# Down linear of the first feed-forward: one product of full size against seven products of quarter blocks

**Trace summary.** How to read it: one execution, slowest core, us unless ns; L and a number is a source line. 1 busy time by engine, 2 the same in 40 slices (tenths; PEclk the granted TensorE clock), 3 DMA queues, 4 the chain that set the end, 5 groups by cost and what they waited for, 6 DMA issues and landing times.

```text
span 1341.6 us, 17461 instructions
## 1 busy us (share of the span) xinstructions
PE 1327.0 (99%) x6892; PEld 1104.7 (82%) x6892; DVE 826.3 (62%) x1171; ACT 628.6 (47%) x911; POOL 54.7 (4%) x73
## 2 busy tenths in 40 slices
PE   9999999999999999999999999999999999999998
PEld 6787877898888888889888778788898888888886
DVE  5679875785554443235535554444877856666897
ACT  6646768553333333223434555333734333434764
POOL 0000000000001111111000000000000500000000
PEclk9999999999999999999999999999999999999999
DMA  9834412423367676776232111233504625323763
GB/s 375 313 125 150 148 50 85 151 80 141 141 193 194 181 190 174 202 186 168 82 112 76 67 63 67 71 100 120 189 17 176 256 94 142 110 99 114 227 205 132
DMA packets 55152, 193.46 MB, mean 144 GB/s; under 512 B 6368, under 2 KB 8672, under 8 KB 53664
## 3 DMA queue, kind: packets, MB, share of 16 engines
q1 hardware_dynamic: 46448, 156.04, 34.0%
q0 software_dynamic: 8624, 36.31, 10.7%
HBM read 184.46 MB, written 28.05 MB: 158 GB/s over the span
## 4 chain that ended last, share of the span: by engine, by line
PE 93%; DVE 4%; ACT 1%; issue 1%; DMA 0%; SPq 0%; DVEq 0%; ACTq 0%
PE banks L693 25%; PE banks L697 25%; PE banks L694 25%; PE banks L1450 3%; PE banks L1449 3%; PE banks L1448 3%; PE banks L1014 1%; PE banks L857 1%; PE banks L997 1%; PE banks L868 1%; PE banks L860 1%; PE banks L1269 1%; PE banks L1305 1%; DVE w_lo L2092 1%; PE banks L985 1%
## 5 line engine op out<-in xcount | busy, mean ns | idle before, releaser
L693 PE MATMUL banks<-h_hi,w_hi 128*128 128x512 f32 (+1 forms) x1208 | 457.4, 380 | 0.2 <-issue 0.2
L694 PE MATMUL banks<-h_hi,w_lo 128*128 128x512 f32 (+1 forms) x1208 | 453.4, 377 | 0.0
L697 PE MATMUL banks<-h_lo,w_hi 128*128 128x512 f32 (+1 forms) x1208 | 448.9, 377 | 0.2 <-DVE h_lo L2559 0.2
L2092 DVE TENSOR_TENSOR w_lo<-raw_w,w_hi 128x1024 fp32r<-128x1024 f32 (+2 forms) x212 | 248.8, 1179 | 231.0 <-ACT w_hi L1486 230.8
L1486 ACT ACTIVATE w_hi<-raw_w 128x1024 fp32r<-128x1024 f32 (+2 forms) x212 | 211.4, 1003 | 188.5 <-PE banks L697 161.5
L693 PEld LDWEIGHTS banks<-h_hi,w_hi 128*128 128x128 f32 x1208 | 227.3, 188 | 46.3 <-issue 5.6
L694 PEld LDWEIGHTS banks<-h_hi,w_lo 128*128 128x128 f32 x1208 | 227.4, 188 | 40.3
L697 PEld LDWEIGHTS banks<-h_lo,w_hi 128*128 128x128 f32 x1208 | 224.4, 188 | 42.6 <-DVE h_lo L2559 0.5
L693 PE MATMUL banks<-a_hi,w_hi 128*128 128x512 f32 (+1 forms) x198 | 72.5, 366 | 0.0
L694 PE MATMUL banks<-a_hi,w_lo 128*128 128x512 f32 (+1 forms) x198 | 72.4, 365 | 0.0
L697 PE MATMUL banks<-a_lo,w_hi 128*128 128x512 f32 (+1 forms) x198 | 72.3, 365 | 0.0
(11 more groups left out here) (361 smaller groups left out, 1994.3 us busy)
## 6 DMA issues: line engine op xcount, KB each, us to landing
raw_w<-in_w_ffn_up SPq DMA_DIRECT2D x44, 512.0 KB, 4.3
raw_w<-in_w_up SPq DMA_DIRECT2D x44, 512.0 KB, 4.1
down_sums<-in_w_down POOLq DMA_DIRECT2D x40, 512.0 KB, 5.2
raw_w<-down_sums SPq DMA_DIRECT2D x25, 512.0 KB, 4.2
raw_w<-in_ada_rows SPq DMA_DIRECT2D x24, 512.0 KB, 3.8
early<-in_ada_turned SPq DMA_DIRECT2D x8, 1024.0 KB, 17.5
raw_w<-in_w_gates SPq DMA_DIRECT2D x16, 512.0 KB, 3.2
raw_w<-in_w_ffn_down SPq DMA_DIRECT2D x16, 448.0 KB, 4.2
```

The lines of the kernel that those rows point to most:

```text
L693: e.matmul(dst, lhs_hi, rhs_hi, start=first, stop=False)
L694: e.matmul(dst, lhs_lo, rhs_hi, start=False, stop=False)
L697: return e.matmul(dst, lhs_hi, rhs_lo, start=False, stop=last)
L2092: e.tensor_tensor(lo[:, 0:n], raw[:, i % RAW, 0:n], hi[:, 0:n].bitcast(F32), ALU.subtract).then_inc(s_lo, 1)
```

**Timings so far.**

| what | value |
|---|---|
| median of 3 runs | 1344.05 us (1343.03 to 1344.56) |
| the profiled execution | 1342.94 us, its span 1341.6 us |
| TensorE busy | 1327.0 us, 99% of the span |
| VectorE, ScalarE busy | 62%, 47% |
| chain of work that ended last | TensorE 93%, VectorE 4%, ScalarE 1%, issue 1% |
| granted TensorE clock, every one of 40 slices | 0.9 or more of full speed |
| down linear of the first feed-forward, from about | 513.7 to 635 us |
| 380 to 490 us, inside the up linear | DMA engines busy 0.72, 194 GB/s; VectorE 54.78 of 110 us |
| 612 to 655 us, end of the down linear and start of `qk2` | TensorE idle 0.45 us in all |
| landing of one weight tile of the up or down linear | 4.2 to 4.3 us (median) |

**Computes.**

```python
def _conv_ffn(h, w_up, conv_w, conv_b, w_down):
    gate, up = jnp.split(h @ w_up, 2, axis=-1)
    gate = _dwconv(gate, conv_w, conv_b)
    return (jax.nn.silu(gate) * up) @ w_down

# first_block
        h2 = _modulate(_rmsnorm(x, norm2_g[l]), mod_l[3], mod_l[4])
        x = x + mod_l[5] * _conv_ffn(h2, ffn_w_up[l], ffn_conv_w[l], ffn_conv_b[l], ffn_w_down[l])
    return _rmsnorm(x, final_norm_g)

# second_block
        h = rms_norm(x, norm_mix_pre[l])
        proj = h @ w_in[l]
        q, k, v, cb, cc, cx, g_att, g_conv = jnp.split(proj, IN_SPLITS, axis=-1)
...
        x = x + rms_norm(f, norm_ffn_post[l])
```

**Patch.** The down linear becomes seven products, each of 11 weight blocks deep, four output blocks wide and 256 tokens long. Five of them take sums or differences of weight quarters, and all but one take differences of activation blocks. The activations' differences are made by VectorE in the second half of the up linear (first two products) and in the same places, where the rest are split while the earlier products run. The weight sums are made during the up linear by GpSimd's accumulating DMAs in 30 paced steps; the sums for `down2` move behind the start of `qk2`. Each product is added into the residual `x` with the gate, or with the gate's negative. Output halves are finished in the order in which the norm wants them, and the norm's steps stand ahead of the weights in each step of VectorE and ScalarE. The squares for the final norm of the first block move into `qk2`.

```diff
+NEXT_KEPT = 5
+BY_BLOCK = 3
...
-    for o in range(KC):
-        l.block("down", "w_ffn_down", o)
+    l.products("down", "w_down1", "down1_sums")
...
+        DOWN_TARGETS = [((FIRST, (0,), -1),), ((SECOND, (0,), 1), (FIRST, (1,), 1)), ((SECOND, (0,), 1),), ((FIRST, BOTH, 1),),
+                        ((SECOND, BOTH, 1),), ((SECOND, (1,), -1), (FIRST, (1,), 1)), ((FIRST, (1,), 1),)]
+        DOWN_BANKS = [(0, 1), (2, 3), (0, 1), (4, 5), (2, 3), (0, 1), (2, 3, 4, 5)]
+        SQUARE_ORDER = ([*FIRST, *SECOND], [*SECOND, *FIRST])
...
+        def a1_part(p, j, count):
+            first, second = slice(j, j + count), slice(HC + j, HC + j + count)
+            early, late = HALVES
+            return {2: a1[:, first, early], 3: a1[:, second, early], 4: a1[:, first, late], 5: apart[:, first, :], 6: a1[:, second, late]}[p]
...
 # TensorE
-            for o in range(KC - 1):
-                b = (turn + o) % 6
-                linear(W["down"] + 3 * o, 3, b, a_hi, a_lo, (s_a_hi, s_a_lo) if o == 0 else None)
-                freed[b] = (s_x1f, o + 1)
...
+            def down_product(p, j, i):
+
+                (hi, lo), w = kept_at(W["down"] + PER_PRODUCT * p + j // 2)[0], slice(j % 2 * T + i * P, j % 2 * T + (i + 1) * P)
+                b, columns = down_place(p, i)
+                if j == 0 and columns == HALVES[0]:
+                    free(b)
+                opens = j == 0 and columns == HALVES[0] and p != 2
+                dst, high_of, low_of = bank[b][:, columns], a1_hi[:, j, p % 2, :], a1_lo[:, j, p % 2, :]
+                e.matmul(dst, hi[:, w], high_of, start=opens, stop=False, skip_group_check=True)
+                e.matmul(dst, lo[:, w], high_of, start=False, stop=False, skip_group_check=True)
+                return e.matmul(dst, hi[:, w], low_of, start=False, stop=j == HC - 1, skip_group_check=True)
...
+            for n in range(PRODUCTS * PER_PRODUCT - BY_BLOCK):
+                p, part = divmod(n, PER_PRODUCT)
+                e.wait_ge(s_lo, W["down"] + n + 1)
+                for j in range(2 * part, min(2 * part + 2, HC)):
+                    down_inputs(p, j)
+                    for i in range(KC // 2):
+                        done = down_product(p, j, i)
...
 # TensorE, start of qk2
-            for t, b in zip(tiles, places):
-                half_linear(t, b, 1, h_hi, h_lo, at=HALF, ready=(h_three.hi.sem, h_three.lo.sem), need=third_ready, done=s_used)
+            side_by_side_halves(1, tiles, places, (h_three.hi.sem, h_three.lo.sem), third_ready, s_used, {})
...
 # VectorE, up linear
-                e.tensor_tensor(y, bank[(b + 1) % 6][:, :], y, ALU.mult).then_inc(s_up_act, 1)
-                e.wait_ge(s_a_hi, f + 1)
-                e.tensor_tensor(a_lo[:, f, :], y, a_hi[:, f, :].bitcast(F32), ALU.subtract).then_inc(s_a_lo, 1)
+                e.tensor_tensor(a1[:, f, :], bank[(b + 1) % 6][:, :], y, ALU.mult).then_inc(s_up_act, 1)
+                if f >= HC:
+                    two_halves = y.rearrange("p (n q) -> p n q", n=2)
+                    e.wait_ge(s_up_act, act1_count(f))
+                    e.tensor_tensor(two_halves, a1[:, f:f + 1, HALVES[0]].to_broadcast([P, 2, HALF]),
+                                    a1[:, f - HC, :].rearrange("p (n q) -> p n q", n=2), ALU.subtract).then_inc(s_up_act, 1)
+                    e.wait_ge(s_a_hi, f - HC + 1)
+                    e.tensor_tensor(a1_lo[:, f - HC, :, :], two_halves, a1_hi[:, f - HC, :, :].bitcast(F32), ALU.subtract).then_inc(s_a_lo, 1)
+                    first, second = a1[:, f - HC, :], a1[:, f, :]
+                    e.tensor_tensor(apart[:, f - HC, :], first[:, HALVES[1]], second[:, HALVES[1]], ALU.subtract).then_inc(s_up_act, 1)
+                    e.tensor_tensor(second[:, HALVES[1]], second[:, HALVES[1]], second[:, HALVES[0]], ALU.subtract).then_inc(s_up_act, 1)
+                    e.tensor_tensor(first[:, HALVES[0]], first[:, HALVES[0]], first[:, HALVES[1]], ALU.subtract).then_inc(s_up_act, 1)
...
 # VectorE, down linear
+            for n in range(PRODUCTS * PER_PRODUCT - BY_BLOCK):
+                p, i = divmod(n, PER_PRODUCT)
+                if n == 31:
+                    for k in range(4, KC):
+                        add_third_squares(0, k)
+                elif n == 34:
+                    third_factor(0)
...
+                low(kept_beyond(n))
+                if p + 2 < PRODUCTS:
+                    down_low(p + 2, i)
+                if i == PER_PRODUCT - 1:
+                    for at in range(len(DOWN_TARGETS[p])):
+                        add_products(p, at)
...
+            def add_product(p, at, i):
...
+                gate = mod[:, 5 * KC + o:5 * KC + o + 1] if sign > 0 else minus_gate[:, o:o + 1]
+                e.scalar_tensor_tensor(out=x_of, in0=src, scalar=gate, in1=x_of, op0=ALU.mult, op1=ALU.add).then_inc(s_x1f, 1)
...
 # GpSimd
+            def sum_of_quarters(n):
...
+                moved(e.dma_start(down1_sums[SUM_AT[p], :, part], io["w_down1"][one, :, part]))
+                e.wait_ge(*s_w1_moved.at(16 * moves))
+                moved(e.dma_start(down1_sums[SUM_AT[p], :, part], io["w_down1"][other, :, part], accum_op=ALU.add))
+
+            def paced(step):
+                e.wait_ge(s_used, W["up"] + 1 + 7 * step // 5)
...
-                    e.wait_ge(s_used, W["up"] + 20 + 2 * (PER_PRODUCT * n + i))
+                    e.wait_ge(s_used, W["qk2"] + 1 + 2 * (PER_PRODUCT * n + i))
```

More of the change, by code:

```diff
@@ L109, in __init__, with products @@
         self.io, self.load, self.tile_load, self.where, self.first, self.n_rows = io, [], [], [], {}, EARLY_ROWS
+    def products(self, group, weights, sums):
+        for p in range(PRODUCTS):
+            w = self.io[weights][PLAIN[p], :, :] if p in PLAIN else self.io[sums][SUM_AT[p], :, :]
+            for i in range(PER_PRODUCT):
+                first, beyond = i * SLOT, min((i + 1) * SLOT, HC * T)
+                self.tile(group, w[:, first:beyond], beyond - first, 2 * i, (beyond - first) // T)
     def row(self):
@@ L177, in load_order @@
         l.block("up2", "w_up2", FC + f)
[L178 to L182, removed]
+    l.products("down2", "w_down2", "down2_sums")
     return l
@@ L430, in two_blocks, with down_places, kept_beyond @@
         low, high = slice(0, P // 2), slice(P // 2, P)
-        down2_sums = nc.dram_tensor("down2_sums", (1 + len(SUMMED), P, HC * T), F32, kind="Internal").ap()
-        loads = load_order({**io, "down2_sums": down2_sums})
+        down1_sums, down2_sums = (nc.dram_tensor(f"down{n}_sums", (1 + len(SUMMED), P, HC * T), F32, kind="Internal").ap() for n in (1, 2))
+        loads = load_order({**io, "down1_sums": down1_sums, "down2_sums": down2_sums})
         W = loads.first
         N_TILES = len(loads.tile_load)
+        def down_places():
+            last_at = {("kept", t % KEPT): t for t in range(W["down"] - KEPT, W["down"])}
+            last_at.update({("input", n): W["down"] - 1 for n in range(RESIDENT)})
+            last_at.update({("next", n): H_FREE for n in range(NEXT_KEPT)})
+            placed = {}
+            for t in range(W["down"], W["qk2"] + 7):
+                kinds = ("kept", "input" if t < H_FREE else "next")
+                places = [("kept", t % KEPT)] if t >= W["qk2"] + 4 else [place for place in last_at if place[0] in kinds]
+                place = min(places, key=lambda of: last_at[of])
+                placed[t], last_at[place] = (place, last_at[place]), t
+            return placed
+        H_FREE = W["down"] + 5 * PER_PRODUCT
+        DOWN_PLACES = down_places()
+        def kept_beyond(n):
+            t = W["down"]
+            while t in DOWN_PLACES and DOWN_PLACES[t][1] <= W["down"] + n:
+                t += 1
+            return t if W["down"] + n < H_FREE - 1 else min(t, W["down"] + n + 4 + max(0, n - 5 * PER_PRODUCT) // 2)
         def kept_at(t):
             u, n, m = t - W["up"], t - W["out2"], t - W["down2"]
+            if t in DOWN_PLACES:
+                (kind, at), last = DOWN_PLACES[t]
+                if kind == "kept":
+                    return (w_hi[:, at, :], w_lo[:, at, :]), last
+                if kind == "next":
+                    return (next_hi[:, at, :], next_lo[:, at, :]), last
+                return tuple(h[:, 2 * at:2 * at + 2, :].rearrange("p k n -> p (k n)") for h in (h_hi, h_lo)), last
             if u in (0, 1, 6):
@@ L1152, in tensor_program, with down_inputs @@
                     linear(W["up"] + o, 1, b, h_hi, h_lo)
-                freed[b] = (s_up_act, o // 2 + 1) if o % 2 else (s_up_conv, o // 2 + 1)
-            turn = (turn + 2 * FC) % 6
-            for o in range(KC - 1):
-                b = (turn + o) % 6
-                linear(W["down"] + 3 * o, 3, b, a_hi, a_lo, (s_a_hi, s_a_lo) if o == 0 else None)
-                freed[b] = (s_x1f, o + 1)
[L1159 to L1177, removed]
+                freed[b] = (s_up_act, act1_count(o // 2)) if o % 2 else (s_up_conv, o // 2 + 1)
+            turn = DOWN_TURN
```

(114 more changed lines are left out.)

223 lines of the change are left out of this document (146 added, 77 removed).

**Predicted.** TensorE was taken to bound the kernel; 9.7 us of its time saved, less about 1 us of waiting at the joints, gave 1335.3 us, 8 in 10 between 1332.5 and 1342.

**After the run.** Slower: a run takes 0.51% more time than it did.

The changed kernel takes 1350.25 us (median of 10 runs, 1347.58 to 1355.25) against 1343.07 us before (10 runs): a ratio of 1.0051, 95% interval 1.0038 to 1.0063. It is slower by 7.2 us, where 1335.3 us was forecast. Its times also spread over 7.7 us, those of before over 1.6 us. Products are numbered from 0 to 6.

A forecast was written before the change was run, and what follows sets the result against it.

The forecast's parts named there:

- 9.7 us of TensorE time saved: Down linear: 924 half-length matmuls take 110.9 us, where 462 full ones and 132 halves took 120.6 us.
- a mean of 88% of the down linear: Down linear: VectorE's weight low parts, activation splits, gated additions and norm steps take some 98 us in 111 us.
- about 1 us of waiting at its start and end: Joints: TensorE waits about 1 us at the down linear's start and the norm between its last block and query linear.
- Splits a product ahead, up to seven weight tiles kept.: Down linear: splits made a product ahead and up to seven kept weight tiles were expected to let VectorE keep up.
- A tile that lands late has slack: Up linear: DMA busy share rises from 0.72 toward 0.9; tiles are used every 5.4 us with three in flight.
- The sums moved behind the query and key linear: Behind the query linear: these sums fall where the DMA engines are idle.
- The losing way that had been named: VectorE, blocked by additions awaiting TensorE, falls behind; late tiles, down linear 125 us, kernel 1348 us; slower 0.09.

**Why the prediction was wrong.**

The forecast of 1335.3 us was a sum that began at the 1344.05 us of the first three runs before (ten gave 1343.07): 9.7 us of TensorE time saved, VectorE able to keep up at a mean of 88% of the down linear, about 1 us of waiting at its start and end, and nothing for the added DMA traffic.

**What was right.** The matmuls cost what was counted: 924 over 256 tokens at 0.120 us against 462 over 512 tokens at 0.227 and 132 over 256 at 0.120 us, 9.7 us less. With the weight sums left out, the first six products run without a wait, in 95.7 us where 792 x 0.120 = 95.0 us. Without any new waits the kernel would stand at about 1343.1 - 9.7 = 1333.4 us.

**The main cause: at the end of the down linear VectorE and ScalarE have more work than TensorE, and start on it late.** From the end of product 5 on (products 0 to 6; 5 is the last but one), the two engines have to add that product, make the first token half's normed input, add the last product, square and sum the whole second half, and split weight tiles. From the first of these additions it is one chain of 23.2 us, in which VectorE is busy 18.7 us and ScalarE 11.1 us, mostly in turns; TensorE has 18.7 us of matmuls from the start of the last product to the point where it needs the last of these squares, so the chain is 4.5 us too long. It also starts about 5 us behind the start of the last product, because the additions stand behind two weight tiles that arrive late. With the weight sums left out, so that their transfers are gone, the kernel still takes 1345.15 us, 11.8 us above the 1333.4, and TensorE waits 10.2 us at this joint between the down linear and the query and key linear.

The length was tried: VectorE's first-half norm made shorter by narrower operations, with nothing else moved, gave 1340.93 us, 4.2 us less. The low parts of six weight tiles made narrower as well gave 1337.82 us, another 3.1 us, though that edit also let the chain start 1 us earlier. So 7.3 of the 11.8 us go with less work for VectorE, and what was left of the waits, 1.9 us for the squares and 1.3 for the last tile, is the late start. The price of that start is read from the traces alone: no run gave the late tiles more buffers. Slower matmuls account for some of the rest: behind the waits the granted clock was 0.91 from 620 to 640 us in that last run.

**The step that failed: a mean in place of a stage.** VectorE's work was summed over the whole down linear, 98 us in 111, 88%, and set beside the 86% that VectorE shows in one stretch of 30 us of the second down linear, where TensorE does not wait. The sum was good (VectorE is busy 96.1 us from the start of the down linear to the end of the chain, with the weight sums left out); its even spread was not. Up to the end of product 5 VectorE is busy 77% of the time, and behind it lies more than TensorE's time allows. The old form squared and summed seven of eight output blocks while the next were multiplied, and left two half-block additions for the end; the new one completes the second token half only with its last two products, so that twelve additions and all eight squares of that half stand behind product 5. The wait there had been put at 1 us together with that at the start of the down linear; it was 8.9 us in the profiled run of the changed kernel, and 10.2 us with the weight sums left out.

**"Splits a product ahead, up to seven weight tiles kept."** That holds for the first five products, 0 to 4. Four of the seven slots lie where the up linear's input was, and end with product 4; five others open only when the first tile of product 5 has been used, so until then tiles of product 5 have three slots. The supply then runs at some 2.4 us a tile (low parts start at 616.1, 620.1, 621.3, 623.8 and 625.9 us), while the kernel's own plan asks for three tiles in two steps of 2.9 us. That is how the additions came to stand behind late tiles, as the trace shows it; no run changed the slots. Putting those additions ahead of one of the two tiles (1352.58 us), or the weights ahead of the norm's steps (1349.04 us), gained nothing that can be told from the changed kernel's 1350.25 us: in each order tried something comes late.

**"A tile that lands late has slack": the second cause, 5.1 us.** The forecast saw the added traffic, but not how long it would last. A step of the sums waits for its own copy and for whatever else it has in flight, and one such transfer lands in 6.3 us in the median (5.2 before). So 30 steps took 278 us and ran 42 us into the down linear, where a tile is used every 2.9 us and not every 5.4. The kernel before has accumulating DMAs in its down linear too, at tiles of 5.0 us (24 in 121), and does not wait. Without the sums the median falls from 1350.25 to 1345.15 us and the spread from 7.7 to 2.1 us; with VectorE's work shortened the same difference is 5.4 us. Even the up linear waited 4.2 us in the profiled run: while GpSimd loaded two pieces at once, two tiles landed 9.9 and 7.4 us after their issue, and the splits of two tiles took 3.0 and 1.8 us in place of 1.2 beside GpSimd's subtraction. The sums moved behind the query and key linear cost nothing that shows: from 680 to 780 us the DMA engines' busy share rose from 0.23 to 0.62, and TensorE is busy the whole time.

**The account of the median:** -9.7 us from the matmuls, +5.1 us from the sums' traffic, measured as a difference, and +11.8 us at the joint, which is what remains and of which two runs took back 7.3 us; in all +7.2 us. The losing way that had been named, VectorE served in order and blocked by additions, late tiles, a down linear of 125 us and 1348 us in all, had a chance of 0.09. It was near in its numbers (the down linear took 121.5 us in the profiled run, and 4.9 us of waiting followed right behind it), partly by luck: the additions did not wait for TensorE, they waited behind late tiles, and 5.1 us of the result are traffic that it did not name. It should have been priced stage by stage.

**What stays open.** What more buffers for the tiles of product 5 would give back of the late start, and how much of the joint is ScalarE's alone, was not tried, nor whether the sums cost by DMA time or in part by GpSimd's subtraction beside VectorE.

**What to carry to other kernels.**

When a linear is cut into products that share outputs, write down for each output when it becomes final, and add up the vector engines' work behind the last of them against the matmul time left there: a mean over the whole linear says nothing about that stretch. If the work is longer than the time, reordering only moves the wait; make the work less, or let outputs finish earlier. A pace set by another engine's progress only keeps a chain of DMAs from running ahead; it does not make it keep up. Check that one step of the chain, with each DMA waiting for the one before, is shorter than the pace, and what its overrun will meet.

**What was not expected of the hardware.**

VectorE's split of a weight tile takes 1.23 us, but 3.03 us where GpSimd subtracted two weight pieces beside it; it ended at 343.02 us, 1.1 us behind the end of the subtraction. The timeline of both engines, changed kernel:

```profile
337.46 1.23 DVE L2212 TENSOR_TENSOR w_lo<-raw_w,w_hi 128x1024 fp32r<-128x1024 f32 x1 [6.56 <-ACT w_hi L1579]
...
339.55 2.39 POOL L3137 TENSOR_TENSOR w_late<-w_late,w_early 128x1024 f32<-128x1024 f32 x1 [9.82 <-DMA w_early<-in_w_down]
...
339.99 3.03 DVE L2212 TENSOR_TENSOR w_lo<-raw_w,w_hi 128x1024 fp32r<-128x1024 f32 x1 [1.31 <-ACT w_hi L1579]
```

The Trainium skill (GPSIMD Engine Reference, "1. Specifications") states that GpSimd shares its SBUF interfaces with VectorE and contends with VectorE instructions that have two SBUF inputs; this pair is such a case, and the trace agrees. VectorE operations with one input in PSUM kept their usual 0.75 and 0.69 us beside later subtractions (371.3, 372.8 and 383.6 us).

Not every wait lowers TensorE's clock. With the weight sums left out, the matmuls behind a wait of 3.1 us, for the last weight tile, start 0.12 us apart, and the granted clock is 1.00; behind the wait of 6.5 us for the squares it was 0.83 from 639 to 655 us. In the changed kernel the wait for the same tile is shorter, 2.8 us, and 15 matmuls behind it start 0.21 us apart. No run here shows what sets these two apart. The stretches behind the three waits (columns as in the result; the first two without the sums, the last the changed kernel):

```profile
622.40:632.80 10.40, 10.34 (x84) 10.13 (x84) 7.54 (x13) 5.16 (x9) 0.00 (x0) 1.00 0.48 154
639.00:655.00 16.00, 15.74 (x112) 15.78 (x113) 8.72 (x20) 7.04 (x14) 0.00 (x0) 0.83 0.03 8
```
```profile
633.60:645.40 11.80, 11.80 (x84) 11.60 (x84) 9.05 (x16) 5.47 (x10) 0.00 (x0) 0.86 0.50 159
```
